# Splitting six of eight chunks of the first MLA projection into two fp32r parts

### What does this kernel compute?

```python
def mla_mixer(x, cos, sin, w_in, g_q, w_uq, g_kv, w_ukv, w_o):
    c = x @ w_in                                   # (256 x 1024) @ (1024 x 576)
    c_q, c_kv, k_pe = jnp.split(c, [256, 512], axis=-1)
    q = (rms_norm(c_q, g_q) @ w_uq)                # k_pe and parts of q are rotated by cos, sin
    kv = (rms_norm(c_kv, g_kv) @ w_ukv)
    ...                                            # causal attention over 8 heads, then @ w_o
for i in range(2):
    x = layer_norm(alpha * x + mixer_i(x))         # mixer 0 = mla_mixer, mixer 1 = mLSTM
    x = layer_norm(alpha * x + grouped_moe(x))
```

### What was edited?

Chunks 0 and 1 stay plain fp32. For chunks 2 to 7 ScalarE writes an fp32r copy (hi) of x and of the weights, VectorE subtracts it from the original to an fp32r rest (lo), and TensorE sums hi·hi, lo·hi and hi·lo. The loop over chunks is now outermost, for both token halves, and the 576 columns are taken as 256 + 320. x and the tables are loaded by ScalarE's queue, the tables right behind chunk 0. The copies stand in ScalarE's program behind the sine and cosine. A root of a constant is added ahead of the norm.

```diff
+        win_lo = w_lo[:, W_IN:W_UQ].rearrange("p (k n) -> p k n", k=DC)
+        A.xT_lo = xT_hi
+        WHOLE = 2
+        C_PARTS = ((slice(0, 256), 0), (slice(256, W_IN_COLS), 2))
...
             for part, ks in enumerate(X_W_IN_PARTS):
-                load(xT[:, ks, :], a["xT"][:, ks, :], f"x_w_in{part}")
                 load(win[:, ks, :], a["mla_in"][:, ks, :], f"x_w_in{part}")
-            load(cols[:, :], a["cols"], "tables_in")
-            load(A.ang.bitcast(I32), a["positions"].partition_broadcast(P), "tables_in")
...
-                    sp.wait_ge(sem("c_ready"), 2 * TC)
+                    sp.wait_ge(sem("c_ready"), TC)
...
+            for part, ks in enumerate(X_W_IN_PARTS):
+                act.dma_start(xT[:, ks, :], a["xT"][:, ks, :]).then_inc(sem(f"x_w_in{part}"), 16)
+                if part == 0:
+                    act.dma_start(cols[:, :], a["cols"]).then_inc(sem("tables_in"), 16)
+                    act.dma_start(A.ang.bitcast(I32), a["positions"].partition_broadcast(P)
+                                  ).then_inc(sem("tables_in"), 16)
             act.wait_ge(sem("consts"), 1)
             act.wait_ge(sem("ang_ready"), 1)
             own.did(nc.scalar.activation(A.sin, A.turns[:, 0], ACT.Sin))
             own.did(nc.scalar.activation(A.cos, A.turns[:, 0], ACT.Abs))
             own.settle()
             nc.scalar.activation(A.cos, A.cos, ACT.Sin, scale=-1.0, bias=half_pi[:, :]).then_inc(sem("rope_ready"), 1)
+            for part, ks in enumerate(X_W_IN_PARTS):
+                for k in range(max(ks.start, WHOLE), ks.stop):
+                    act.wait_ge(sem(f"x_w_in{part}"), 32)
+                    nc.scalar.copy(A.xT_hi[:, k], xT[:, k]).then_inc(sem("c_hi"), 1)
+                    nc.scalar.copy(A.win_hi[:, k], win[:, k]).then_inc(sem("c_hi"), 1)
+            own.did(nc.scalar.activation(A.rs[:, 0, 0:1], eps[:, :], ACT.Sqrt))
+            own.settle()
...
+            for k in range(WHOLE, DC):
+                n = 2 * (k - WHOLE)
+                dve.wait_ge(sem("c_hi"), n + 1)
+                V.tensor_tensor(A.xT_lo[:, k], xT[:, k], A.xT_hi[:, k].bitcast(F32), ALU.subtract
+                                ).then_inc(sem("c_lo"), 1)
+                dve.wait_ge(sem("c_hi"), n + 2)
+                V.tensor_tensor(win_lo[:, k], win[:, k], A.win_hi[:, k].bitcast(F32), ALU.subtract
+                                ).then_inc(sem("c_lo"), 1)
...
-            for t in range(TC):
-                for k in range(DC):
-                    for part, ks in enumerate(X_W_IN_PARTS):
-                        if t == 0 and k == ks.start:
-                            pe.wait_ge(sem(f"x_w_in{part}"), 32)
-                    last = mm(bank[t][:, :], xT[:, k, t * P:(t + 1) * P], win[:, k, 0:512], start=(k == 0),
-                              stop=(k == DC - 1))
-                last.then_inc(sem("c_ready"), 1)
-            for t in range(TC):
-                for k in range(DC):
-                    last = mm(bank[2 + t][:, 0:ROPE], xT[:, k, t * P:(t + 1) * P], win[:, k, 512:576],
-                              start=(k == 0), stop=(k == DC - 1))
-                last.then_inc(sem("c_ready"), 1)
+            for k in range(WHOLE):
+                pe.wait_ge(sem(f"x_w_in{k}"), 32)
+                for t in range(TC):
+                    for cs, b in C_PARTS:
+                        mm(bank[b + t][:, 0:cs.stop - cs.start], xT[:, k, t * P:(t + 1) * P], win[:, k, cs],
+                           start=(k == 0), stop=False, skip_group_check=True)
+            for k in range(WHOLE, DC):
+                n = 2 * (k - WHOLE)
+                for t in range(TC):
+                    ts = slice(t * P, (t + 1) * P)
+                    for x, w, his, los in ((A.xT_hi, A.win_hi, n + 2, 0), (A.xT_lo, A.win_hi, n + 2, n + 1),
+                                           (A.xT_hi, win_lo, n + 2, n + 2)):
+                        if t == 0:
+                            pe.wait_ge(sem("c_hi"), his)
+                            if los:
+                                pe.wait_ge(sem("c_lo"), los)
+                        for cs, b in C_PARTS:
+                            last = mm(bank[b + t][:, 0:cs.stop - cs.start], x[:, k, ts], w[:, k, cs], start=False,
+                                      stop=(k == DC - 1 and w is win_lo), skip_group_check=True)
+                    if k == DC - 1:
+                        last.then_inc(sem("c_ready"), 1)
```

More of the change, by code:

```diff
@@ L206, in build_trunk @@
             rt = v(2, 2, S)
+            c_hi_at = v.at
             qpe = v(2, 2, S)
@@ L360, in build_trunk @@
         w_lo = rounded("w_lo", M_RING * UNIT, ring_at)
+        W_IN_COLS = Q_RANK + KV_RANK + ROPE
+        win_lo = w_lo[:, W_IN:W_UQ].rearrange("p (k n) -> p k n", k=DC)
+        A.win_hi = rounded("win_hi", DC * W_IN_COLS, arena_at + 4 * (A.c_hi_at + DC * S))[:, :].rearrange(
+            "p (k n) -> p k n", k=DC)
+        A.xT_hi = rounded("c_xT_hi", DC * S, arena_at + 4 * A.c_hi_at)[:, :].rearrange("p (k s) -> p k s", k=DC)
+        A.xT_lo = xT_hi
+        assert A.c_hi_at + DC * (S + W_IN_COLS) <= arena_floats - 2 * UNIT
+        WHOLE = 2
+        C_PARTS = ((slice(0, 256), 0), (slice(256, W_IN_COLS), 2))
         SECOND_BY_POOL = 3
@@ L662, in _ @@
                 for part in range(2):
-                    own.did(nc.scalar.activation(A.sq[:, part], bank[t][:, part * 256:part * 256 + 256], ACT.Square,
+                    own.did(nc.scalar.activation(A.sq[:, part], bank[2 * part + t][:, 0:256], ACT.Square,
                                                  accum_out=A.ss[:, t, part:part + 1]))
@@ L954, in _ @@
                     ch = slice(part * 256, part * 256 + 256)
-                    V.tensor_scalar(A.cn[:, t, ch], bank[t][:, ch], A.rs[:, t, part:part + 1], None, ALU.mult
+                    V.tensor_scalar(A.cn[:, t, ch], bank[2 * part + t][:, 0:256], A.rs[:, t, part:part + 1], None, ALU.mult
                                     ).then_inc(sem("cn_ready"), 1)
             for t in range(TC):
-                dve.wait_ge(sem("c_ready"), TC + t + 1)
-                V.tensor_copy(A.kr[:, t], bank[2 + t][:, 0:ROPE].rearrange("p (b f) -> p b f", b=2).unsqueeze(2)
+                V.tensor_copy(A.kr[:, t], bank[2 + t][:, 256:256 + ROPE].rearrange("p (b f) -> p b f", b=2).unsqueeze(2)
                               .broadcast_to([P, 2, HEADS_PER_ROPE, HALF])).then_inc(sem("cn_ready"), 1)
```

### Where does the old version spend its time?

One profiled execution on the slowest core, in us unless ns is written; L12 is line 12 of the kernel. 1 busy time (PEld: TensorE's weight loads), 2 busy tenths in 40 slices (PEclk: granted clock), 3 DMA queues, 4 the chain that ended last, 5 costly groups with the idle time before them and its releaser, 6 DMA issues.

```text
span 797.4 us, 11626 instructions
## 1 busy us (share of the span) xinstructions
PE 761.8 (96%) x4524; PEld 451.0 (57%) x4524; DVE 314.4 (39%) x639; ACT 215.4 (27%) x361; POOL 67.5 (8%) x99
## 2 busy tenths in 40 slices
PE   6999999999999999999999999979899999999994
PEld 2768454444344434469999997757444344434441
DVE  1426163211121112168775578876511121112114
ACT  0324041101110111065553665331401110111013
POOL 3130031000000000041221000001200000000000
PEclk9999999999999999999999999999999999999998
DMA  8955553999999999994331433049699999999991
GB/s 329 415 225 242 194 229 153 423 420 421 420 421 422 421 421 422 422 417 150 115 117 55 162 126 136 1 178 386 249 423 420 421 420 421 422 422 421 422 398 53
DMA packets 35593, 245.91 MB, mean 308 GB/s; under 512 B 4320, under 2 KB 5088, under 8 KB 7008
## 3 DMA queue, kind: packets, MB, share of 16 engines
q1 hardware_dynamic: 35552, 245.36, 75.7%
HBM read 244.29 MB, written 1.05 MB: 308 GB/s over the span
## 4 chain that ended last, share of the span: by engine, by line
PE 87%; DVE 7%; ACT 2%; issue 1%; DMA 1%; SPq 1%; DVEq 0%; ACTq 0%
PE bank L1582 28%; PE bank L1612 14%; PE bank L1542 6%; PE bank L1560 4%; PE bank L1415 3%; PE bank L1640 3%; PE bank L1641 3%; PE bank L1642 3%; PE bank L1403 2%; PE bank L1780 2%; PE bank L1781 2%; PE bank L1782 2%; PE bank L1429 1%; PE bank L1359 1%; DMA ring<-in_mla_in 1%
## 5 line engine op out<-in xcount | busy, mean ns | idle before, releaser
L1582 PE MATMUL bank<-ring,arena 128*64 128x512 f32 x768 | 168.4, 594 | 0.6 <-issue 0.6
L1582 PEld LDWEIGHTS bank<-ring,arena 128*64 128x64 f32 x768 | 54.4, 137 | 107.4 <-issue 104.4
L1144 DVE TENSOR_TENSOR arena<-arena,bank 128x512 f32<-128x512 f32 x16 | 11.0, 687 | 216.3 <-ACT arena L742 216.3
L1612 PE MATMUL bank<-ring,arena 128*64 128x512 f32 x384 | 85.0, 595 | 0.0
L1642 PE MATMUL bank<-xT_r,w_lo 128*128 128x256 f32 x248 | 70.6, 285 | 0.0
L742 ACT ACTIVATE arena<-bank 128x512 f32<-128x512 f32 x16 | 9.6, 598 | 206.9 <-PE bank L1582 206.9
L1542 PE MATMUL bank<-arena 128*128 128x128 bf16 x864 | 55.9, 221 | 2.1 <-DVE arena L1089 2.1
L1582 PE MATMUL bank<-arena 128*64 128x512 f32 x256 | 56.5, 594 | 0.0
L1612 PEld LDWEIGHTS bank<-ring,arena 128*64 128x64 f32 x384 | 26.5, 137 | 49.2 <-issue 48.0
L1542 PEld LDWEIGHTS bank<-arena 128*128 128x128 bf16 x864 | 52.9, 99 | 2.6 <-issue 2.2
L1640 PE MATMUL bank<-xT_r,w_hi 128*128 128x256 f32 x168 | 49.7, 296 | 0.0
(11 more groups left out here) (299 smaller groups left out, 1172.1 us busy)
## 6 DMA issues: line engine op xcount, KB each, us to landing
ring<-in_moe SPq DMA_DIRECT2D x144, 1024.0 KB, 15.8
arena<-in_moe SPq DMA_DIRECT2D x48, 1024.0 KB, 18.4
ring<-in_mlstm SPq DMA_DIRECT2D x24, 1024.0 KB, 4.8
ring<-in_mla_o SPq DMA_DIRECT2D x1, 4096.0 KB, 24.7
ln_gb<-in_ln SPq DMA_DIRECT2D x4, 1024.0 KB, 10.2
ring<-in_mla_ukv SPq DMA_DIRECT2D x1, 2048.0 KB, 15.5
ring<-in_mla_in SPq DMA_DIRECT2D x3, 576.0 KB, 8.5
ring<-in_mla_uq SPq DMA_DIRECT2D x1, 1536.0 KB, 11.1
```

The lines of the kernel that those rows point to most:

```text
L1582: last = mm(bank[4 + m][side[e], :], E.xg[:, k, side[e]], w[:, m, e], start=(k == 0), stop=(k == DC - 1), skip_group_check=True)
L1612: last = mm(bank[5 - half][side[e], :], E.hT[:, f, side[e]], w[:, ff, e], start=(f == 0), stop=(f == FC - 1), skip_group_check=True)
```

### How fast was the old version?

| what | value |
|---|---|
| time, median of 3 runs | 796.69 us (795.63 to 798.48) |
| the profiled execution's own time, and its span | 799.16 us, 797.4 us |
| PE busy over the span | 761.8 us (96%) |
| share of PE in the chain that ended last | 87% |
| mean granted TensorE clock | 0.989 of full speed |
| first pair of 512-column fp32 records, at 5.06 us | 2.08 us |
| second pair, at 7.56 us | 1.87 us |
| ScalarE fp32r copy of 1024 columns (L651), mean | 1045 ns |
| in the stretch 26 to 29 us: last wait of TensorE before L1403 | transposed rows scaled by VectorE (L964), 28.05 to 28.93 us |

### What did the forecast say?

TensorE was taken to bound the changed part; 3.5 us less work, mostly lost to copies behind the sine and both halves' norm, left 0.4 us gained at the projections, passed on one for one: 796.2 us, 8 in 10 between 794.4 and 798.2.

### Faster or slower?

Run time went up by 1.1%.

| | before | changed |
|---|---|---|
| time, median of 16 runs each | 797.43 us (795.63 to 801.87) | 806.38 us (802.02 to 811.53) |
| ratio, 95% interval | | 1.0111 (1.0094 to 1.0129) |
| profiled execution: time, span | 799.16, 797.4 us | 806.35, 804.6 us |
| projections start (L1403 before, L1444 changed) | 29.03 us | 35.51 us |

I had forecast 796.2 us, between 794.4 and 798.2. The changed kernel is slower by 806.38 - 797.43 = 8.95 us. In the profiled pair the projections start 35.51 - 29.03 = 6.48 us later and the stage behind them (L1437, before L1396) 53.48 - 46.37 = 7.11 us later; the spans differ by 7.2 us. So all that this pair shows is lost by 54 us, and nothing later gives it back. The pair explains less than the medians only because the profiled execution of the kernel before took 799.16 us, 1.73 us above its own median; that of the changed kernel lies at its median.

A forecast was written before the change was run, and what follows sets the result against it.

The forecast's parts named there:

- what the queue change does to the positions: Start of the kernel: with the tables loaded behind chunk 0, positions land at 7 to 8 us instead of 15.26.
- keep ahead of TensorE's 1.6 us a chunk: Split chunks: copies at 0.9 to 1.0 us and subtractions at about 1.1 us a chunk outpace TensorE.
- from 10.53 us it runs without a gap: Kernel before: TensorE runs unbroken from 10.53 us to the 64-column tail, which ends at 27.1 us.
- The rival: TensorE's clock: half pace for some 4 us after the new idle stretch loses 2 us, giving 798.3 us; no separate chance.
- the idle stretch ahead of the first copied chunk: Before the fp32r blocks: TensorE idles until about 14.2 us, as copies stand behind the sine.
- the end of the program would move as the start does: Later stages: a PE chain without a fixed moment passes the start's gain or loss on about one for one.
- The fp32r block of 256 + 320 columns in three terms: Split product: one block costs about 0.8 us; twelve take 9.4 to 9.6 us instead of about 13.
- A chunk's two subtractions: Split chunks: VectorE's subtractions for one chunk take about 1.1 us with overhead.
- The copies were put behind the sine: Before the split product: ScalarE begins to copy at about 13.2 us, after the sine and cosine.
- The end of the product: End of the split product: near 23.9 us, 3 us earlier than before.
- the norm of both token halves: Ahead of the projections: squares, roots, scaling and transposes of both halves come behind 23 us; projections start at about 28.6 us.
- the 3.5 us saved on TensorE: Twelve split blocks: some 3.5 us less TensorE work, most of it not collected.

### Why was the prediction wrong?

**The main cause: on ScalarE's queue the last part of x arrived some 10 us too late.** In the profile of the changed kernel it was issued at 4.27 us and was there at 24.4 us; before, the last parts of x and of its weights were both in at 14.72 us. Once the sync queue no longer carried x, it went on at once to 7,680 KB of later weights. Between 14 and 24 us it moved 243 packets with 3.98 MB, and ScalarE's queue 235 packets with 0.42 MB. With x on ScalarE's queue and only the later weights held until x was there, the kernel took 799.69 us instead of 806.38: 6.7 us are the sharing of the DMA engines, and the queue is not slow by itself. With x put back on the sync queue and the whole split kept, it took 796.24 us, ratio 1.0004 (0.9987 to 1.0020); there the tables were also the first loads on ScalarE's queue, which let the copies begin at 12.2 us instead of 14.0. With x and the tables moved to ScalarE's queue and nothing split, it took 812.68 us against 797.42.

**The step that failed.** The prediction asked what the queue change does to the positions, and said of the copies and subtractions that they "keep ahead of TensorE's 1.6 us a chunk". That took for granted that x lands as early from the other queue as from the old one. ScalarE did not keep ahead: it stood idle for 4.95 us for chunk 6. The time of landing of x was never a term of the sum, though the old order (a part of x, its weights, and only then the rest) was what had protected it. A line of the kernel before shows that landings already set the pace:

```profile
14.76 0.30 PEld L1359 LDWEIGHTS bank<-ring,xT 128*128 128x128 f32 x2 [0.96 <-DMA ring<-in_mla_in]
```

The prediction read "from 10.53 us it runs without a gap" from a row of 28 records whose ends are modelled. The weight loads of TensorE waited 0.96 us for a DMA at 12.65 us and again at 14.76, and the chain of waits ran through the DMA of the last weights until 14.72 us. The Trainium skill states, in "DMA: Bandwidth & Descriptors", section "Issuing engines are not separate DMA queues", that transfers started by different engines run on the same 16 DMA engines and interleave. The trace agrees: the two queues moved 243 and 235 packets in the same 10 us.

**The rival was real but bound to the wrong gap.** The prediction named TensorE's clock as the way to the slower side, for the idle stretch ahead of the first copied chunk, at 2 us. That stretch was followed by a granted clock of 0.58 and 0.57 from 16 to 20 us, yet it cost nothing: the wait for x came after it. It did cost with the later weights held back, where x is in time: there the product took 10.6 us from its first fp32r matmul, with a granted clock of 0.50 from 16 to 18 us, instead of the 9.3 us with x on the sync queue and a clock of 1.00. In the changed kernel the stretches that cost are behind the late x (0.64 and 0.51 from 26 to 30 us) and behind the wait for the norm (0.50 from 34 to 36 us). With matmuls that nobody reads in the idle stretches the clock stayed at 1.00 and the profiled kernel reached the end of the projections' 80 records 2.6 us earlier. The medians, 805.71 and 806.38 us, don't tell the two apart, so this share of the clock rests on one pair of profiles.

**What held.** The prediction said that the end of the program would move as the start does, and in the profiles it did: 7.11 us late at 54 us, 7.2 us at the end. The fp32r block of 256 + 320 columns in three terms was put at 0.8 us; at full pace pairs start every 0.27 us, and three make 0.8. (One sum has a slip: 0.94 + 0.23 us a block make 14.0 us for twelve plain blocks, not about 13. Scaled to twelve blocks, the last 20 records, 8.85 us, and the tail, 3.52 us, give 13.3, so a saving of 3.5 to 4 us stands.) A chunk's two subtractions were put at 1.1 us and took 0.42 + 0.76 us. The copies were put behind the sine, from 13.2 us; they began at 13.99 us in the changed kernel and at 12.21 with x on the sync queue. The end of the product was put near 23.9 us and the projections at 28.6. With x on the sync queue the product was done at 22.4 us and the projections began at 27.55, 1.5 us ahead of before: the start behind the sine and the norm of both token halves, now behind the product, take back 2.0 of the 3.5 us saved on TensorE, where the forecast had 3.1. The medians, 796.24 and 797.42 us, do not settle that gain. Executions with the same mean granted clock over the program speak for it: at 0.992 the four with x on the sync queue took 796.0 to 796.2 us and the six of the kernel before 797.4 to 797.9 (at 0.989 the two do not differ, 798.5 against 798.4 to 799.0). That the median of this kernel meets the forecast of 796.2 us is in part luck, as its projections began 1.05 us ahead of the forecast.

**What stays open.** The changed kernel's times spread over 9.5 us (802.02 to 811.53), the kernel before's over 6.2 us. In the kernel before the mean granted clock goes with the time: in its 25 runs beside the experiments, 802.3 us at 0.985 and 795.4 to 797.5 at 0.994. In the changed kernel that is not all: at the same 0.983 two executions took 806.35 and 806.50 us and three 810.72 to 811.53. The profiled one is of the lower group, and what the others add was not traced. For the unsplit kernel with x on ScalarE's queue the first 41 us account for 11.7 of 15.3 us. The share of the earlier tables in the run with x on the sync queue was not measured alone.

### What carries over to other kernels?

When a load moves to another queue, list what the old queue will send in its place, and compare packet sizes: a transfer in small packets next to one in large packets gets turns, not bytes. Order within one queue was protecting the first operands; if they must move, hold the bulk behind them until they have landed. In a change made of several parts, the part that looks like plumbing needs its own line in the sum.

### What did the runs show of the hardware beyond what I expected?

Two queues with work at the same time moved 243 and 235 packets in 10 us, though these held 16.4 KB and 1.8 KB each on average. So the last 256 KB of x, in their small packets, took 20.2 us from issue to landing beside the large ones; ahead of them, in one queue, no part took more than 8.0 us, and on the second queue with the large ones held back 9.8 us. Issuing from a second engine had all parts of x out by 4.95 us instead of 5.92, and x and its weights were complete at 24.43 us instead of 14.72.

Waits of TensorE of 1.64, 2.03 and 2.35 us in the changed kernel were followed by windows at a granted clock of 0.50 to 0.64, and so was one of 4.58 us in the unsplit kernel with x on ScalarE's queue (0.50 from 24 to 28 us). With x on the sync queue a wait of 1.73 us ahead of the transposes left it at 1.00, and with the later weights held back one of the same 1.73 us was followed by 0.50. So the length of a wait alone doesn't tell whether the clock falls.

At the start of a trace the granted clock can read 1.00 while TensorE runs at half the pace: in the changed kernel the eight records of chunk 0 took 4.21 us and the eight of chunk 1 2.21 us, with 1.00 in every window of both.
